# Attention in a two-layer hybrid block: two sets of queries, keys and values, and the next head pair's projections inside the current pair's units

## The chip, the cores and the metric

The kernel runs on one core of a Trainium2 chip. The metric is the device time of one execution in microseconds (us), the median of several. TensorE (PE) does the matmuls, VectorE (DVE), ScalarE (ACT) and GpSimd (POOL) the rest, SyncE (SP) and ACT issue most DMA.

## The reference

Two layers over 512 latent tokens with a prefix of 256 context tokens, width 1024. Each layer is a mixer with three branches (multi-head attention with low-rank queries and keys, a Fourier mixing, a state space), merged by gates, and a squared-ReLU MLP. What bears on the change is the attention: 8 heads, in each a query and key of 64 columns plus 32 rotated ones; the rotated key is shared by all heads.

```python
def attend(q_nope, q_rope, k_nope, k_rope, v):
    s = einsum('bqhd,bkhd->bhqk', q_nope, k_nope) + einsum('bqhr,bkr->bhqk', q_rope, k_rope)
    p = softmax(s * ATTN_SCALE, axis=-1)
    return einsum('bhqk,bkhd->bqhd', p, v)

o_attn = latent_attention(qn, qr, concat([ckn, kn]), concat([ckr, kr]), concat([cv, v]))
if update_ctx:
    co_attn = attend(cqn, cqr, ckn, ckr, cv)
```

Latent queries look at all 768 keys, context queries at the 256 context keys. Layer 0 updates the context too, layer 1 does not.

## The kernel before

Everything is float32, split into a high and a low part, so that a product is three matmuls (high by high, high by low, low by high). High parts are copies that ACT makes from PSUM, low parts are differences that DVE makes.

In each layer the attention runs as four **head pairs** (h2 = 0 to 3), each as **units** of one head and 128 queries: 12 units in layer 0 (u = 0 to 7 latent with 768 keys, u = 8 to 11 context with 256 keys), 8 in layer 1. A unit is: scores on PE (L1055), their maximum on DVE (L2076, L2080), the exponent on ACT with the row sum (L1671), reciprocal and scaling on DVE (L2088, L2092), six transposes of the probabilities on PE (L1106), and a copy of these out of PSUM on ACT (L1698). Of four units (two query blocks of both heads) PE then makes a **mixing group** with the values V, in three thirds (L1069): two groups of latent queries, and in layer 0 a third group, of one third, for the context. Scores of unit u + 2 are issued ahead of the transposes of unit u.

Each engine has an order written out by hand, in the functions pe_layer, act_layer and dve_layer; semaphores join them. PSUM holds four pairs of banks of 1024 columns: scores in pairs 0 and 1, transposed probabilities in pair 2, V and the mixed output in pair 3.

There is **one set** of queries, keys and values (kkh, kkl, qqh, qql, vv). So the next pair's projections (L926) stand at the pair's end, after its last scores: parts of the first query (project_q) at the last two units, then the rest, the second query, and the keys (project_k). DVE rotates the queries (L1842 to L1847, three operations of 512 columns for 512 queries), ACT copies the high parts (copy_query L1604, copy_keys L1600), DVE makes the low parts (L2052, L2057). Then PE does the last mixing group, scores 0 and 1 of the next pair, and V (project_v, L955). In layer 0 PE also does small products for the modulation (L590, pe_turn L600). The shared rotated key's low half is doubled by a DVE cast (L2063).

Beside the units, ACT copies the high parts of the other two branches' outputs (osh, ofh, L1690) in pair 1, and DVE makes the first three of their low parts (osl, L2098) in pair 2; the merge after pair 3 needs them. ACT copies a pair's mixed output (L1716), DVE makes its low part (L2116); V of the next pair waits for that.

Of the kernel before, what the change touches and what calls it, by code (L numbers as in the profile page):

```python
# [56 lines left out]
VALUES_PAIR = (2, 3)  # L57
# [79 lines left out]
def build(nc, A, out, book):  # L137
    ctx = ExitStack()
    with ctx:
# [86 lines left out]
        kkh = rest("kkh", 15360, [P, 2, TOK], F32R)  # L226
        kkl = (rest("kkl0", 86016, [P, TOK], F32R), at("kkl1", HREG + 27648, [P, TOK], F32R))
        qqh = rest("qqh", 49152, [P, 2, TOK], F32R)
        qql = [at(f"qql{j}", HREG + 30720 + 3072 * j, [P, TOK], F32R) for j in range(2)]
        qqt = [at(f"qqt{j}", HREG + 30720 + 3072 * j, [P, TOK]) for j in range(2)]  # L230
        vv = rest("vv", 55296, [P, TOK // P, P])
# [193 lines left out]
        kr_split = signal("kr_split")  # L425
        v_done = signal("v_done")
# [32 lines left out]
        def pair(p, n):  # L459
            return ps[:, p % 4, 0:n]  # L460

# [273 lines left out]
        def pe_layer(pe, l):  # L735
# [184 lines left out]
            def project(p, h2, block, xs, m, first, last):  # L920

                w = (t0 + pair_tile(h2)) % W_SLOTS
                hi, lo = (v[:, w, block * P:block * P + P] for v in (whi, wlo))
                for i, (ww, xx) in enumerate(((hi, xs[0]), (hi, xs[1]), (lo, xs[0]))):
                    for a, b in spans(m):
                        ins = pe.matmul(ps[:, p, a:b], ww, xx[:, a:b], start=(first and i == 0), stop=(last and i == 2))  # L926
                return ins

            def project_q(h2, j, kts=range(KQ), p=None):

                if j == 0 and kts[0] == 0:
                    wait_w(pe, t0 + pair_tile(h2))
                    if h2 == 0:
                        pe.wait_ge(z_lo.sem, z_lo.at((l, 0, KQ - 1)))
                for k in kts:
                    ins = project(j if p is None else p, h2, 5 * j + k, (zqh[:, k], zql[:, k]), n, k == 0, k == KQ - 1)
                if kts[-1] == KQ - 1:
                    if j and h2 == 0:
                        ins.then_inc(w_used.sem, w_used.mark(t0 + pair_tile(h2)))
                    else:  # L940
                        ins.then_inc(q_done.sem, q_done.mark((l, h2, j)))

            def project_k(h2, p=2):
                for k in range(KKV):
                    ins = project(p, h2, KQ + k, (zkvh[:, k], zkvl[k]), TOK, k == 0, k == KKV - 1)
                if h2:
# [4 lines left out]
            def project_v(h2, p=3):  # L951
                pe.wait_ge(vw_in[h2 % 2].sem, vw_in[h2 % 2].at((l, h2)))
                for b in range(TOK // P):
                    for k in range(KKV):
                        ins = pe.matmul(ps[:, p, b * P:b * P + P], zkv[:, k, b * P:b * P + P], vws[h2 % 2][:, k, :],  # L955
                                        start=(k == 0), stop=(k == KKV - 1), skip_group_check=True)
                ins.then_inc(v_done.sem, v_done.mark((l, h2)))
# [16 lines left out]
            for s, (what, k) in enumerate(order):  # L974
# [30 lines left out]
                elif what == "key":  # L1005
                    wait_w(pe, t0 + pair_tile(0))
                    pe.wait_ge(z_lo.sem, z_lo.at((l, 1, KKV - 1)))
                    project_k(0, p)
                elif what == "query":
                    project_q(0, k, range(KQ), p)  # L1010

            def branch(seq):
# [7 lines left out]
                elif seq == 0:  # L1020
                    pe.wait_ge(exp_ready.sem, exp_ready.at((l, 3, 2 * nq - 1)))
# [19 lines left out]
            units = [(j, b) for b in range(nq) for j in range(2)]  # L1041
            for h2 in range(4):

                def scores(u):
                    j, b = units[u]
                    if u < 2:
                        pe.wait_ge(q_lo.sem, q_lo.at((l, h2, j)))
                        pe.wait_ge(k_lo.sem, k_lo.at((l, h2, j)))
                    if u >= 2:
                        pe.wait_ge(exp_ready.sem, exp_ready.at((l, h2, u - 2)))  # L1050
                    keys = spans(TOK) if b < 4 else [(512, 768)]
                    qh, ql = (v[0:96, b * P:b * P + P] for v in (qqh[:, j], qql[j]))
                    for i, (q, k) in enumerate(((qh, kkh[:, j]), (ql, kkh[:, j]), (qh, kkl[j]))):
                        for a, e in keys:
                            ins = pe.matmul(ps[:, u % 2, a:e], q, k[0:96, a:e], start=(i == 0), stop=(i == 2))  # L1055
                    ins.then_inc(sc_done.sem, sc_done.mark((l, h2, u)))

                def mix(g, third):

                    kb = range(6) if g < 2 else range(4, 6)  # L1060
                    if third == kb[0] // 2:
                        if g == 0:
                            pe.wait_ge(v_act.sem, v_act.at((l, h2)))
                        pe.wait_ge(pt_evac.sem, pt_evac.at((l, h2, 4 * g + 3)))
                    for c in kb:
                        if c // 2 != third:
                            continue
                        for j in range(2):
                            ins = pe.matmul(ps[j * VH:(j + 1) * VH, 3, 256 * g:256 * g + 256],  # L1069
                                            vv[:, c, j * VH:(j + 1) * VH], pts[pt_slot(l, h2, g)][:, j, c, :],  # L1070
                                            start=(c == kb[0]), stop=(c == 5))
                    if third == 2:
                        ins.then_inc(pv_done.sem, pv_done.mark((l, h2, g)))

                modulation = ADA_FIRST + h2 if l == 0 else None
                if h2 == 0:
                    pe.wait_ge(g_ready.sem, g_ready.at((l, N_GATES - 1)))
                    if l:
                        pe.wait_ge(k_lo.sem, k_lo.at((l, 0, 1)))
                    project_v(0, VALUES_PAIR[l])  # L1080
                    pe.wait_ge(kr_split.sem, kr_split.at((l, "low")))
                    pe.wait_ge(k_lo.sem, k_lo.at((l, 0, 1)))
                    scores(0)
                    scores(1)
                else:
                    scores(0)
                    scores(1)
                    pe.wait_ge(ol_ready.sem, ol_ready.at((l, h2 - 1)))
                    project_v(h2)
# [1425 lines left out]
```

## Time and profile before

| | |
|---|---|
| median of 3 runs | 2196.62 us (2194.53 to 2198.16) |
| profiled execution, its own time | 2192.62 us |
| its span | 2190.8 us |
| mean granted clock of TensorE | 0.993 |
| PE busy | 2136.2 us (98%) |
| PE weight loads busy | 1778.8 us (81%) |
| DVE busy | 1260.8 us (58%) |
| ACT busy | 505.2 us (23%) |
| POOL busy | 901.6 us (41%) |

The span is what the profiler recorded of that execution; all times below are us from its start. The two attention stages lie at about 411 to 597 us (layer 0) and 1587 to 1721 us (layer 1). "Idle" is time in which an engine had nothing running, with the instruction whose end released it.

### The profile page before, as it was taken

How to read it: one execution, taken by the hardware profiler on the slowest of the kernel's cores; microseconds unless marked ns; L12 is line 12 of the kernel's file. 1: busy time of each engine (PE TensorE's matmuls, PEld its weight loads, DVE VectorE, ACT ScalarE, POOL GpSimd, SP SyncE). 2: the span in 40 equal slices, each digit the busy share in tenths (PEclk: the TensorE clock that was granted, in tenths of full speed). 3: DMA queues.
4: the chain of work that ended last, by engine and by line, in shares of the span. 5: the costliest groups of instructions: out<-in, count | busy, mean ns of one | idle time of the engine just before them, and what ended most of it. 6: DMA issues, size and time to landing. Idle time of an engine off the chain costs nothing.

```text
span 2190.8 us, 30697 instructions
## 1 busy us (share of the span) xinstructions
PE 2136.2 (98%) x12532; PEld 1778.8 (81%) x12532; DVE 1260.8 (58%) x1925; ACT 505.2 (23%) x814; POOL 901.6 (41%) x492
## 2 busy tenths in 40 slices
PE   6999999999999999999999999999999999999998
PEld 4888888766788888888888888888777787888886
DVE  7998981566664446364565424594267756353453
ACT  3115021354401220110201102312255312010010
POOL 2441442200144344443444443445411356766662
PEclk9999999999999999999999999999999999999999
DMA  7363354233363422222223254536310552322221
GB/s 279 102 139 101 119 198 130 86 115 118 134 220 113 187 103 96 68 72 93 78 87 101 72 221 169 129 126 222 118 49 21 190 180 84 115 96 96 96 97 67
DMA packets 105391, 267.81 MB, mean 122 GB/s; under 512 B 22650, under 2 KB 42490, under 8 KB 103470
## 3 DMA queue, kind: packets, MB, share of 16 engines
q1 hardware_dynamic: 68928, 190.87, 25.5%
q10 hardware_dynamic: 36334, 75.07, 10.5%
q8 instruction: 99, 1.62, 0.3%
q14 instruction: 30, 0.25, 0.0%
HBM read 227.56 MB, written 37.88 MB: 121 GB/s over the span
## 4 chain that ended last, share of the span: by engine, by line
PE 87%; DVE 9%; DMA 1%; ACT 1%; issue 1%; SPq 0%; POOL 0%; DVEq 0%; POOLq 0%; ACTq 0%
PE ps L472 66%; PE ps L1055 3%; PE ps L1069 2%; PE ps L926 2%; PE ps L1106 2%; PE ps L481 2%; PE ps L590 2%; DVE t_out L2222 2%; DVE t_in L2222 1%; PE ps L785 1%; PE ps L967 1%; PE ps L1002 1%; PE ps L487 1%; PE ps L955 1%; PE ps L915 1%
## 5 line engine op out<-in xcount | busy, mean ns | idle before, releaser
L1298 POOL TENSOR_SCALAR whi<-raw 128x1024 fp32r<-128x1024 f32 x244 | 272.6, 1117 | 1237.4 <-PE ps L472 671.6
L1301 POOL TENSOR_TENSOR wlo<-raw,whi 128x1024 fp32r<-128x1024 f32 x244 | 629.5, 2580 | 20.4
L472 PE MATMUL ps<-hh,whi 128*128 128x512 f32 (+1 forms) x1560 | 465.7, 355 | 0.3 <-DVE ada L616 0.3
L472 PE MATMUL ps<-hh,wlo 128*128 128x512 f32 (+1 forms) x1560 | 462.4, 353 | 0.0
L472 PE MATMUL ps<-hl,whi 128*128 128x512 f32 (+1 forms) x1560 | 461.7, 352 | 0.0
L472 PEld LDWEIGHTS ps<-hh,whi 128*128 128x128 f32 x1560 | 254.7, 188 | 43.7 <-ACT mr L1736 1.0
L472 PEld LDWEIGHTS ps<-hl,whi 128*128 128x128 f32 x1560 | 254.6, 188 | 43.0 <-issue 0.2
L472 PEld LDWEIGHTS ps<-hh,wlo 128*128 128x128 f32 x1560 | 254.1, 188 | 42.3
L2155 DVE SCALAR_TENSOR_TENSOR x<-ps,ada,x 128x512 f32<-128x512 f32 x120 | 75.5, 659 | 341.5 <-PE ps L472 341.4
L472 PE MATMUL ps<-midh,whi 128*128 128x512 f32 (+1 forms) x768 | 233.7, 358 | 1.8 <-DVE midl L2185 1.8
L472 PE MATMUL ps<-midh,wlo 128*128 128x512 f32 (+1 forms) x768 | 231.1, 355 | 0.0
L472 PE MATMUL ps<-midl,whi 128*128 128x512 f32 (+1 forms) x768 | 230.8, 355 | 0.0
L2181 DVE TENSOR_TENSOR ms<-mr 128x768 f32<-128x768 f32 (+1 forms) x64 | 82.0, 1280 | 181.0 <-ACT mr L1736 180.8
L2185 DVE TENSOR_TENSOR midl<-ms,midh 128x768 fp32r<-128x768 f32 (+1 forms) x64 | 168.0, 2625 | 2.4 <-DVE ms L2181 0.2
L1736 ACT ACTIVATE mr<-ps 128x768 f32<-128x768 f32 (+1 forms) x64 | 45.0, 704 | 520.1 <-PE ps L472 510.7
L472 PEld LDWEIGHTS ps<-midh,whi 128*128 128x128 f32 x768 | 126.2, 188 | 25.3 <-DVE midl L2185 3.0
L472 PEld LDWEIGHTS ps<-midl,whi 128*128 128x128 f32 x768 | 126.5, 188 | 22.0
L472 PEld LDWEIGHTS ps<-midh,wlo 128*128 128x128 f32 x768 | 125.9, 188 | 21.6
L1506 ACT ACTIVATE gt<-ps,b_gate 128x768 f32<-128x768 f32 (+1 forms) x48 | 38.2, 795 | 271.0 <-PE ps L472 259.5
L2076 DVE TENSOR_REDUCE mx<-ps 128x1 f32<-128x768 f32 (+1 forms) x80 | 67.9, 849 | 42.6 <-PE ps L1055 42.6
L1322 ACT ACTIVATE sqt<-x 128x768 f32<-128x768 f32 (+1 forms) x40 | 30.1, 759 | 200.0 <-DVE x L2155 179.9
L1698 ACT COPY pt<-ps 128x768 f32<-128x768 f32 (+1 forms) x80 | 57.4, 717 | 66.0 <-PE ps L1106 65.4
(259 smaller groups left out, 2972.2 us busy)
## 6 DMA issues: line engine op xcount, KB each, us to landing
raw<-in_w_main SPq DMA_DIRECT2D x244, 512.0 KB, 3.3
ada_gap<-in_ada_w SPq DMA_DIRECT2D x40, 512.0 KB, 10.5
ada_mixer<-in_ada_w SPq DMA_DIRECT2D x32, 512.0 KB, 4.0
g_d<-gt ACTq DMA_DIRECT2D x24, 384.0 KB, 2.4
gl<-g_d ACTq DMA_DIRECT2D x8, 1152.0 KB, 7.0
ada_first<-in_ada_w SPq DMA_DIRECT2D x16, 512.0 KB, 15.3
cout_d<-cz SPq DMA_DIRECT2D x12, 512.0 KB, 5.0
cout<-cout_d ACTq DMA_DIRECT2D x6, 1024.0 KB, 9.0
```

Of the source, the lines that this page charges most:

```text
L472: ins = pe.matmul(ps[:, p % 4, a:b], ww[:, w % W_SLOTS, kw * P:(kw + 1) * P], xx[:, kx, a:b], start=(first and i == 0 and j == 0), stop=(l ...
L481: pe.matmul(ps[:, p, a:b], ww[:, w % W_SLOTS, k * P:(k + 1) * P], hh[:, k, a:b], start=(k == 0 and ww is whi), stop=False)
L1055: ins = pe.matmul(ps[:, u % 2, a:e], q, k[0:96, a:e], start=(i == 0), stop=(i == 2))
L1298: pool.tensor_scalar(whi[:, u, :], raw[:, u % 2, :], 1.0, 0.0, ALU.mult, ALU.add).then_inc(w_split.sem, 1)
L1301: pool.tensor_tensor(wlo[:, u, :], raw[:, u % 2, :], whi[:, u, :].bitcast(F32), ALU.subtract).then_inc(w_split.sem, 1)
L1698: act.copy(pts[pt_slot(l, h2, g)][:, j, k0:6, q0:q0 + P], ps[:, 2, k0 * P:TOK].rearrange("p (k q) -> p k q", q=P)).then_inc(pt_evac.sem, p ...
L1736: act.activation(mr[:, m % 2, 0:n], pair(t % mlp_pairs(l), n), ACT.Relu).then_inc(relu_ready.sem, relu_ready.mark((l, q, m)))
L2076: dve.tensor_reduce(mx[:, c:c + 1], ps[:, u % 2, (0 if b < 4 else 512):TOK], AXX, ALU.max).then_inc(max_ready.sem, max_ready.mark((l, h2, u)))
L2155: ins = dve.scalar_tensor_tensor(x[:, m, a:b], pair(p, n)[:, a:b], ada[:, l, ada_tile(row, m), s:s + 1], x[:, m, a:b], ALU.mult, ALU.add)
L2181: dve.tensor_tensor(ms[:, m % 2, 0:n], mr[:, m % 2, 0:n], mr[:, m % 2, 0:n], ALU.mult).then_inc(msq_ready.sem, msq_ready.mark((l, q, m)))
L2185: dve.tensor_tensor(midl[:, m, 0:n], ms[:, m % 2, 0:n], midh[:, m, 0:n].bitcast(F32), ALU.subtract).then_inc(midl_ready.sem, midl_ready.ma ...
L2222: do(dve, dve.tensor_tensor(o, a, b, op), key or ("step", steps_done[0]))
```

## The change

There are **two sets** of queries, keys and values; a pair uses the set h2 % 2. PSUM is addressed by columns in one flat row of 4096. The next pair's projections move from the pair's end into its units.

- Layer 0: keys of the next pair at unit 8, its first query (512 latent columns) at unit 9, its second at unit 11, in score banks that the context units leave free. V is made at unit 1 of the own pair, and the context columns of both queries at unit 3, in a spare bank.
- Layer 1: the next pair's first query at unit 2, its second at unit 4, its keys and four of six blocks of V at unit 6; the last two blocks of V at unit 1 of the own pair.
- At the boundary PE does scores 0 of the next pair, then (layer 0) the turn and the context mixing or (layer 1) a third of the last mixing group, then scores 1. The other two thirds in layer 1 stand in units 0 and 1 of the next pair, and the output's copy and low part follow at unit 2.
- The copies and first low parts of the other branches' outputs stand in pair 3, in both layers.
- Four DMAs on ACT's queue (move_shared_keys) carry the shared rotated key to the other set; the DVE cast goes.

```diff
+        kkh = (at("kkh0", HREG, [P, 2, TOK], F32R), rest("kkh1", 15360, [P, 2, TOK], F32R))
...
+            pe.wait_ge(kr_moved.sem, kr_moved.at((l, 2)))
+            pe.wait_ge(k_lo.sem, k_lo.at((l, 0, 1)))
+            scores(0, 0)
+            scores(0, 1)
             for h2 in range(4):
...
                 for u, (j, b) in enumerate(units):
                     if u + 2 < len(units):
-                        scores(u + 2)
+                        scores(h2, u + 2)
+                    if l and h2 and u < 2:
+                        mix(h2 - 1, 1, u + 1)
                     if u >= 5 and (u - 5) % 4 < 3:
-                        mix((u - 5) // 4, (u - 5) % 4)
-                    if h2 < 3 and u >= len(units) - 2:
-
-                        pe.wait_ge(exp_ready.sem, exp_ready.at((l, h2, len(units) - 2)))
-                        project_q(h2 + 1, 0, range(u - len(units) + 2, u - len(units) + 3))
+                        mix(h2, (u - 5) // 4, (u - 5) % 4)
+                    if l == 0 and h2 and u == 1:
+                        pe.wait_ge(ol_ready.sem, ol_ready.at((l, h2 - 1)))
+                        project_v(h2, SPARE_AT[0], range(TOK // P), "last")
+                    if l == 0 and h2 and u == 3:
+                        pe.wait_ge(v_act.sem, v_act.at((l, h2, "last")))
+                        project_q(h2, 0, SPARE_AT[0] - LAT, [(LAT, TOK)], None)
+                        project_q(h2, 1, SPARE_AT[0] - LAT + CTX, [(LAT, TOK)], "tile")
+                    if l and h2 and u == 1:
+                        pe.wait_ge(v_act.sem, v_act.at((l, h2, "first")))
+                        project_v(h2, SPARE_AT[1], range(4, TOK // P), "last")
+                    if h2 < 3 and l == 0:
+                        if u == 8:
+                            project_k(h2 + 1, KEYS_AT)
+                        if u == 9:
+                            project_q(h2 + 1, 0, QUERIES_AT[0][0], [(0, LAT)], "main0")
+                        if u == 11:
+                            pe.wait_ge(exp_ready.sem, exp_ready.at((l, h2, 10)))
+                            project_q(h2 + 1, 1, QUERIES_AT[0][1], [(0, LAT)], "main1")
+                    elif h2 < 3:
+                        if u == 2:
+                            pe.wait_ge(v_act.sem, v_act.at((l, h2, "last")))
+                            wait_w(pe, t0 + pair_tile(h2 + 1))
+                            project_q(h2 + 1, 0, QUERIES_AT[1][0], [(0, LAT)], "main0")
+                        if u == 4:
+                            pe.wait_ge(q_lo.sem, q_lo.at((l, h2 + 1, "main0")))
+                            project_q(h2 + 1, 1, QUERIES_AT[1][1], [(0, LAT)], "main1")
+                        if u == 6:
+                            pe.wait_ge(exp_ready.sem, exp_ready.at((l, h2, 6)))
+                            project_k(h2 + 1, KEYS_AT)
+                            pe.wait_ge(q_lo.sem, q_lo.at((l, h2 + 1, "main1")))
+                            project_v(h2 + 1, SPARE_AT[1], range(4), "first")
                     pe.wait_ge(p_ready.sem, p_ready.at((l, h2, u)))
...
                 if h2 < 3:
-                    project_q(h2 + 1, 0, range(2, KQ))
-                    pe.wait_ge(exp_ready.sem, exp_ready.at((l, h2, len(units) - 1)))
-                    project_q(h2 + 1, 1)
-                    pe.wait_ge(pt_evac.sem, pt_evac.at((l, h2, len(units) - 1)))
-                    project_k(h2 + 1)
-                else:
-                    branch(0)
-                if l == 0:
-                    pe_turn(pe, modulation)
-                for third in range(3):
-                    if third == 2 or groups == 2:
-                        mix(groups - 1, third)
+                    scores(h2 + 1, 0)
+                    if l == 0:
+                        pe_turn(pe, modulation)
+                        mix(h2, 2, 2)
+                    else:
+                        mix(h2, 1, 0)
+                    scores(h2 + 1, 1)
+            branch(0)
...
+            def move_shared_keys():
+                act.wait_ge(w_used.sem, w_used.at(l * N_TILES + gate_tile(N_GATES - 1)))
+                act.wait_ge(kr_split.sem, kr_split.at((l, 2)))
+                act.dma_start(kkh[0][64:96, :, :].bitcast(F32), kkh[1][64:96, :, :].bitcast(F32)).then_inc(kr_moved.sem, kr_moved.mark((l, 0), 16))
+                for j in range(2):
+                    act.dma_start(kkl[0][j][64:96, :].bitcast(F32), kkl[1][0][64:96, :].bitcast(F32)).then_inc(
+                        kr_moved.sem, kr_moved.mark((l, "low", j), 16))
+                act.dma_start(kkl[1][1][64:96, :].bitcast(F32), kkl[1][0][64:96, :].bitcast(F32)).then_inc(
+                    kr_moved.sem, kr_moved.mark((l, 2), 16))
...
+                    if h2 == 3 and 1 <= u < 7:
...
+                    if l == 0 and h2 < 3:
+                        if u in (8, 9):
+                            copy_keys(h2 + 1, u - 8, KEYS_AT)
+                        if u == 10:
+                            copy_query(h2 + 1, 0, QUERIES_AT[0][0], LAT)
+                    elif h2 < 3:
+                        if u == 6:
+                            copy_keys(h2 + 1, 0, KEYS_AT)
...
                     if u + 2 < len(units):
-                        maximum(u + 2)
...
+                        maximum(h2, u + 2)
...
+                    if l and h2 < 3:
+                        if u in (2, 4):
+                            rotate_query(h2 + 1, u // 4, QUERIES_AT[1][u // 4], LAT)
+                        if u in (3, 5):
+                            low_query(h2 + 1, u // 4, QUERIES_AT[1][u // 4], LAT)
+                        if u == 7:
+                            for k in range(2):
+                                low_keys(h2 + 1, k, KEYS_AT)
+                    if l and h2 and u == 2:
+                        low_mixed(h2 - 1)
+                    if h2 == 3 and 2 <= u < 5:
...
                 if h2 < 3:
...
+                    if l == 0:
+                        rotate_query(h2 + 1, 1, QUERIES_AT[0][1], LAT)
+                        low_query(h2 + 1, 1, QUERIES_AT[0][1], LAT)
+                    maximum(h2 + 1, 0)
+                    maximum(h2 + 1, 1)
```

DVE in layer 1, the last unit of a pair and what follows it, in before. Numbers behind a name tell buffers apart; "waits" names semaphores.

```order
L2088 RECIPROCAL rsm<-sm 128x1 [waits exp_ready]
L2092 TENSOR_SCALAR pr<-pr,rsm 128x768 [waits rsum_ready]
L1842 TENSOR_TENSOR ps<-ps,rope 32x512 [waits q_done]
L1844 TENSOR_TENSOR qqt_102<-ps,rope 32x512
L1847 TENSOR_TENSOR ps<-qqt_102,ps 32x512 [waits ropes]
L1842 TENSOR_TENSOR ps<-ps,rope 32x512 [waits q_done]
L1844 TENSOR_TENSOR qqt_103<-ps,rope 32x512
L1847 TENSOR_TENSOR ps<-qqt_103,ps 32x512 [waits ropes]
L2052 TENSOR_TENSOR qql_100<-ps,qqh 96x512 [waits q_hi]
L2057 TENSOR_TENSOR kkl_97<-ps,kkh 64x768 [waits k_hi]
L2052 TENSOR_TENSOR qql_101<-ps,qqh 96x512 [waits q_hi]
L2057 TENSOR_TENSOR kkl_98<-ps,kkh 64x768 [waits k_hi]
```

DVE in layer 1, units 2 and 3 of a pair after the first (h2 = 1 or 2), in the changed kernel:

```order
L2227 RECIPROCAL rsm<-sm 128x1 [waits exp_ready]
L2232 TENSOR_SCALAR pr<-pr,rsm 128x768 [waits rsum_ready]
L2208 TENSOR_REDUCE mx<-ps 128x1 [waits sc_done]
L2211 TENSOR_SCALAR nmx<-mx 128x1 [waits max_ready]
L1949 TENSOR_TENSOR ps<-ps,rope 32x512 [waits q_done]
L1951 TENSOR_TENSOR qqt_105<-ps,rope 32x512
L1954 TENSOR_TENSOR ps<-qqt_105,ps 32x512 [waits ropes]
L2193 TENSOR_TENSOR oal<-ps,oah 128x512 [waits oh_ready]
L2227 RECIPROCAL rsm<-sm 128x1 [waits exp_ready]
L2232 TENSOR_SCALAR pr<-pr,rsm 128x768 [waits rsum_ready]
```

A query's rotation and the previous pair's output low part, which stood behind the pair's last scaling (L2092), now stand between the scaling of unit 2 and that of unit 3 (L2232).

ACT at the end of a pair in layer 1, in before:

```order
L1698 COPY pt_106<-ps 128x6x128 [waits pt_done] x2
L1604 CAST qqh<-ps 96x512 [waits ropes]
L1600 CAST kkh<-ps 64x768 [waits w_used]
L1604 CAST qqh<-ps 96x512 [waits ropes]
L1600 CAST kkh<-ps 64x768 [waits w_used]
L1716 CAST oah<-ps 128x512 [waits pv_done]
```

and in the changed kernel:

```order
L1748 ACTIVATE pr,sm<-ps,nmx 128x768 [waits pt_done,nmax_ready]
L1793 COPY pt_110<-ps 128x6x128 [waits pt_done]
L1657 CAST kkh_96<-ps 64x768 [waits w_used] x2
L1793 COPY pt_110<-ps 128x6x128 [waits pt_done]
L1672 COPY vv_107<-ps 128x512 [waits v_done]
L1748 ACTIVATE pr,sm<-ps,nmx 128x768 [waits pt_done,nmax_ready]
```

The two key copies now stand between the probability copies (pt) of units 6 and 7, and the first exponent of the next pair follows the copy of V's first four blocks.

## Rows read from the trace of the kernel before

**Rows 1.** Windows, both attention stages: us, busy time by engine, PEclk, DMA share, GB/s.

```profile
411.00:597.00 186.00, 173.42 (x1272) 128.25 (x1272) 123.11 (x246) 94.39 (x180) 17.12 (x10) 0.98 0.31 111
1587.00:1721.00 134.00, 129.60 (x814) 99.75 (x813) 92.84 (x178) 74.94 (x128) 18.07 (x11) 0.97 0.13 41
```

**Rows 2.** Waits of PE in layer 0's stage: us in total, times, longest.

```profile
PE ps L1055 <- DVE kkl L2057: 6.4, 6, 1.6
```

**Rows 3.** Windows: layer 0's third and second pair boundary, layer 1's first units.

```profile
560.00:566.00 6.00, 6.00 (x35) 5.57 (x35) 3.87 (x8) 1.49 (x3) 0.00 (x0) 0.72 0.00 0
510.00:516.00 6.00, 3.87 (x26) 2.94 (x23) 5.87 (x9) 2.44 (x4) 0.00 (x0) 1.00 0.08 23
1600.00:1609.00 9.00, 8.07 (x30) 6.77 (x31) 5.61 (x12) 5.35 (x9) 0.00 (x0) 0.62 0.23 73
```

**Rows 4.** Timeline of PE (start, us): unit 7 of pairs 0, 2, 3; a boundary; layer 1's start.

```profile
438.35 0.60 PE L1055 MATMUL ps<-kkh,qqh 96*128 96x512 f32 x2
...
530.57 0.59 PE L1055 MATMUL ps<-kkh,qqh 96*128 96x512 f32 x2
...
575.92 0.60 PE L1055 MATMUL ps<-kkh,qqh 96*128 96x512 f32 x2
...
462.67 0.51 PE L600 MATMUL ps<-early,rows_mixer 128*128 128x8 f32 x4
463.11 1.08 PE L1069 MATMUL ps<-pt,vv 128*64 128x256 f32 x8
...
1600.59 0.59 PE L1055 MATMUL ps<-kkh,qqh 96*128 96x512 f32 x2 [2.04 <-DVE qql L2052]
```

**Rows 5.** Chain that ended last, layer 1, V of pairs 1 to 3: start, us, what.

```profile
1633.89 2.69 PE ps L955 x24
...
1651.81 0.66 PE ps L1106 x6
1652.46 1.01 PE ps L1069 x8
1653.48 0.89 PE ps L926 x3
...
1655.02 4.88 PE ps L926 x24
1659.90 2.74 PE ps L1069 x24
1662.64 2.32 PE ps L1055 x12
...
1696.86 2.69 PE ps L955 x24
```

**Rows 6.** Groups of DVE, layer 1's stage: form, times, busy, mean ns, idle before.

```profile
L2076 DVE TENSOR_REDUCE mx<-ps 128x1 f32<-128x768 f32 x32 | 30.6, 957 | 11.2 <-PE ps L1055 11.2
L2092 DVE TENSOR_SCALAR pr<-pr,rsm 128x768 f32<-128x768 f32 x32 | 19.8, 620 | 1.1
L2057 DVE TENSOR_TENSOR kkl<-ps,kkh 64x768 fp32r<-64x768 f32 x8 | 7.6, 954 | 14.3 <-ACT kkh L1600 14.0
L1847 DVE TENSOR_TENSOR ps<-qqt,ps 32x512 f32<-32x512 f32 x8 | 5.6, 701 | 0.3
L2052 DVE TENSOR_TENSOR qql<-ps,qqh 96x512 fp32r<-96x512 f32 x8 | 5.4, 681 | 0.1
L2088 DVE RECIPROCAL rsm<-sm 128x1 f32<-128x1 f32 x32 | 5.0, 155 | 6.7 <-ACT pr L1671 6.7
L2063 DVE CAST kkl<-kkl 32x768 fp32r<-32x768 f32 x1 | 0.6, 551 | 0.0
```

**Rows 7.** Groups of ACT, layer 1's stage.

```profile
L1671 ACT ACTIVATE pr<-ps,nmx 128x768 f32<-128x768 f32 x32 | 29.1, 911 | 7.4 <-DVE nmx L2080 7.4
L1600 ACT CAST kkh<-ps 64x768 fp32r<-64x768 f32 x8 | 6.4, 795 | 5.8 <-PE ps L926 5.7
L1604 ACT CAST qqh<-ps 96x512 fp32r<-96x512 f32 x8 | 4.7, 582 | 11.8 <-DVE ps L1847 11.8
```

**Rows 8.** The page's DMA issues: KB each, us to landing.

```profile
g_d<-gt ACTq DMA_DIRECT2D x24, 384.0 KB, 2.4
```

More of the change, by code:

```diff
@@ L1041, in pe_layer @@
             units = [(j, b) for b in range(nq) for j in range(2)]
-            for h2 in range(4):
[L1044 to L1089, printed above, removed]
@@ new lines, in scores @@
+            def scores(h2, u):
+                j, b = units[u]
+                r = h2 % 2
+                if u == 0 and h2:
+                    pe.wait_ge(k_lo.sem, k_lo.at((l, h2, 1)))
+                    pe.wait_ge(q_lo.sem, q_lo.at((l, h2, "main0")))
+                elif u < 2:
+                    pe.wait_ge(k_lo.sem, k_lo.at((l, h2, j)))
+                    pe.wait_ge(q_lo.sem, q_lo.at((l, h2, f"main{j}")))
+                if u >= 2:
+                    pe.wait_ge(exp_ready.sem, exp_ready.at((l, h2, u - 2)))
+                elif h2:
+                    pe.wait_ge(exp_ready.sem, exp_ready.at((l, h2 - 1, len(units) - 2 + u)))
+                s0 = scores_at(l, u)
+                qh, ql = (v[0:96, j, b * P:b * P + P] for v in (qqh[r], qql[r]))
+                for i, (q, k) in enumerate(((qh, kkh[r][:, j]), (ql, kkh[r][:, j]), (qh, kkl[r][j]))):
+                    for a, e in spans(TOK) if b < 4 else [(512, TOK)]:
+                        ins = pe.matmul(flat[:, s0 + a:s0 + e], q, k[0:96, a:e], start=(i == 0), stop=(i == 2))
+                ins.then_inc(sc_done.sem, sc_done.mark((l, h2, u)))
@@ new lines, in mix @@
+            def mix(h2, g, third):
+                kb = range(6) if g < 2 else range(4, 6)
+                if third == kb[0] // 2:
+                    if g == 0:
+                        pe.wait_ge(v_act.sem, v_act.at((l, h2, "last")))
+                        if h2:
+                            pe.wait_ge(ol_ready.sem, ol_ready.at((l, h2 - 1)))
+                        if h2 and l == 0:
+                            pe.wait_ge(q_lo.sem, q_lo.at((l, h2, "ends")))
+                    pe.wait_ge(pt_evac.sem, pt_evac.at((l, h2, 4 * g + 3)))
+                for c in kb:
+                    if c // 2 != third:
+                        continue
+                    for j in range(2):
+                        ins = pe.matmul(ps[j * VH:(j + 1) * VH, 3, 256 * g:256 * g + 256],
+                                        vv[h2 % 2][:, c, j * VH:(j + 1) * VH], pts[pt_slot(l, h2, g)][:, j, c, :],
+                                        start=(c == kb[0]), stop=(c == 5))
+                if third == 2:
+                    ins.then_inc(pv_done.sem, pv_done.mark((l, h2, g)))
@@ L2061, in dve_layer @@
+            homes = [1024 * TURN[order.index(("query", j)) % 4] for j in range(2)]
             for j in range(2):
-                low_keys(0, j, TURN[order.index(("key", 0)) % 4])
-            dve.tensor_copy(kkl[1][64:96, :], kkl[0][64:96, :].bitcast(F32)).then_inc(
-                kr_split.sem, kr_split.mark((l, "low")))
+                low_keys(0, j, 1024 * TURN[order.index(("key", 0)) % 4])
             for j in range(2):
-                rotate_query(0, j, pairs[j])
+                rotate_query(0, j, homes[j], n)
@@ L2118, in split_low @@
+            for i in range(3):
+                dve.wait_ge(os_hi.sem, os_hi.at((l, 3 + i)))
+                dve.tensor_tensor(ofl[:, i, 0:n], of[:, i, 0:n], ofh[:, i, 0:n].bitcast(F32),
+                                  ALU.subtract).then_inc(os_lo.sem, os_lo.mark((l, 3 + i)))
+            dve.wait_ge(oh_ready.sem, oh_ready.at((l, 3)))
+            if l == 0:
+                modulate(3)
+            low_mixed(3)
             def split_low(m):
```

370 lines of the change are left out of this document (226 added, 144 removed).

## The prediction

> **What bounds the kernel now.** I read the windows over the two attention stages first. TensorE (PE) is the busy engine in both: 173.42 of 186.00 us in layer 0, 129.60 of 134.00 us in layer 1, at a mean granted clock of 0.98 and 0.97 [rows 1]. So a stage can give back what PE idles, 12.6 and 4.4 us, and what the clock takes, and no more: the change removes no matmul. VectorE (DVE) is at two thirds, ScalarE (ACT) at about half.
>
> Then PE's waits. In layer 0, six waits of 6.4 us in all, the longest 1.6, lie ahead of scores and end on the low halves of the keys (L2057) [rows 2]: two at each of the three boundaries between head pairs, 6.4 / 3 = 2.13 us a boundary. There PE has finished the next pair's projections and has nothing left, while DVE rotates two queries and then makes two query lows and two key lows, one behind the other. Layer 1 has no such gap: its chain runs through 24 mixing matmuls straight into the scores [rows 5]. The work that layer 0 does not have there, a mixing group of three thirds, covers the vector work.
>
> Then the clock in windows: the 6 us behind layer 0's third boundary run at 0.72, those behind the second boundary, with a gap of the same size, at 1.00, and layer 1's first units at 0.62 [rows 3], behind a gap of 2.04 us [rows 4]. The stretch behind the first boundary reads as that behind the third. So two of layer 0's three gaps of 2.13 us brought a stretch at the lower of the two levels (1.2 GHz for part of the time), at 6 x 0.28 = 1.7 us each.
>
> The changed kernel's time is measured against 2192.62 us, the time of the profiled execution; the median of the three runs shown is 2196.62, 4.0 us above, and I add that at the end. 0.2% is 4.4 us.
>
> **The change part by part, layer 0.** From unit 7 of pair 0 to unit 7 of pair 3 there are 575.92 - 438.35 = 137.57 us, and the last of the three periods is 45.35 [rows 4]. That one holds a boundary gap and a slow stretch, but no copies or lows of the other branches' outputs (the L1690 and L2098 work of pairs 1 and 2): 45.35 - 2.13 - 1.7 = 41.5 us of its own. Over the three, 137.57 - 3 x 41.5 - 3 x 2.13 - 2 x 1.7 = 3.3 us are then those copies and lows.
> After the change keys and the first query are ready long before the boundary: projected at units 8 and 9, copied and split beside units 10 and 11. The second query is not: it is projected at unit 11, the last. From its end, DVE rotates (3 x 0.70), ACT copies 0.58, DVE makes the low 0.68 [rows 6, 7], with handovers 3.5 us. PE has a context unit's transposes (two blocks of six, a third of 0.66), scores of 1.16, the turn, 463.11 - 462.67 = 0.44 [rows 4], and one mixing third of 1.01 [rows 5]: 2.8. So scores 1 wait 0.7. The new pair's first maximum stands on DVE behind that low: 3.5 + maximum 0.96 + its scaling, one column as the reciprocal's 0.16, + exponent 0.91 [rows 6, 7] = 5.5, with handovers 5.6; PE is through scores 1 at 3.5 + 1.16 = 4.7: another 0.9. A period becomes 41.5 + 1.6 = 43.1, three make 129.3: **-8.3**. The copies and lows of pairs 1 and 2 all go to pair 3. There DVE has no rotations for a next pair, but PE has no projections to fill with either. The bounds are 0 and the 3.3 of before; I take half, **+1.6**. Layer 0: **-6.7**.
> The price assumes that the moved waits hide: V of the pair at unit 1 waits for the previous pair's output low, which DVE makes at unit 0, and two whole units of scores are queued on PE ahead of it.
>
> **Layer 1.** From the V projection of pair 1 to that of pair 3 there are 1696.86 - 1633.89 = 62.97 us [rows 5]. PE's own work in a pair, from the chain: V 2.69, eight scores of 1.16 (half of 2.32), eight transposes of 0.66, three thirds of 1.01 and three in 2.74, projections 2 x 0.89 + 4.88 [rows 5] = 29.7. So before has 62.97 - 59.4 = 3.6 us over, and that is the same copies and lows, since the boundary has no gap. What the change puts in:
> (a) *Boundary.* Keys are projected at unit 6, then PE does V for four blocks 2.69 x 4/6 = 1.8, transposes 0.7, a third 1.0, transposes 0.7 [rows 5]: ready for the next pair's scores after 4.2. ACT's key copies stand behind the probability copy of unit 6, which waits for those transposes: 1.8 + 0.7, then that copy and two key copies, 768 columns and 0.80 each [rows 7], the second key low 0.95 [rows 6]: 5.85, with handovers 6.0. **1.8 us** idle, three times, 5.4. The mixing group that covered this in before is split: one third goes behind scores 0 and two into the next pair.
> (b) *Unit 3.* The first query is projected at unit 2. On DVE its rotation (3 x 0.70), and in pairs 1 and 2 the previous pair's output low (512 columns, as the query low's 0.68), now stand ahead of unit 3's reciprocal 0.16 and scale 0.62 [rows 6]: 3.6 to 3.7 us after the projection. PE has transposes 0.66 and scores 1.16, 1.8 less the overlap of their ends, to fill it with, say 1.65: **2.0** idle in pairs 1 and 2, 1.3 in pair 0, none in pair 3: 5.3.
> (c) Unit 5 has the same for the second query, but with a third of the mixing as cover: 0.3 x 3 = 0.9.
> (d) The copies and lows in pair 3: half of 3.6, **+1.8**; bounds 0 and 3.6.
> Together 5.4 + 5.3 + 0.9 + 1.8 - 3.6 = **+9.8**. Neither wait had a counterpart in before, where rotations stood at the pair's end behind all eight scales. The bound below is nothing for (a) and (b), if ACT or DVE run ahead of where I put them; above, the waits cost what they are.
>
> **Starts and DMA.** DVE's cast of the shared key low (0.55 [rows 6]) goes, four ACT-queue transfers take its place, and their issue stands ahead of the first key copies. In layer 0 I set it at 0: ACT loses what DVE gains. In layer 1 the gap of 2.04 [rows 4] ends on DVE, whose lows start with the keys; I take **-0.35**, the cast less a part of that issue, between bounds of -0.55 and +0.5. Scores wait for the transfers (kr_moved). The nearest transfer of that queue, g_d, takes 2.4 us to land [rows 8]; the V projection of 2.69 and two copies and lows lie between, so I cost this at nothing; without that cover it would be under 2.4 us, twice. The load of the next V weights moves on ACT's queue by a unit or two and has most of a pair to land: nothing. SP's weight order is unchanged.
> Sum: -6.7 + 9.8 - 0.35 = **+2.7 us** at the present clock, the two slow stretches of layer 0 removed and the one at layer 1's start kept.
>
> **The clock.** After the change there are nine waits of 1.3 to 2.0 us in new places: three boundaries in layer 0 (0.7 and 0.9 close together), three boundaries and three units 3 in layer 1. In before, of four gaps of 2.04 to 2.13 us three were followed by a slow stretch and one was not [rows 3, 4]. The nine are shorter, so I let two of nine be followed by 1.7 us: **+3.4**.
> The Trainium skill, "TensorE: Matmul & The Clock Gate", section "A second HAM failure mode: psum-queue depth-cycling", describes a kernel whose frequent small PE idles between groups of matmuls made the clock swing between its two levels, at a loss of throughput. The rows agree in part: one gap of 2.13 us left the clock at 1.00. By the skill's case all nine would count, which is rival 3.
> **Forecast: 2192.6 + 2.7 + 3.4 = 2198.7 for an execution like the profiled one, 2202.7 as a median**, slower by 0.3%.
>
> **Rivals.**
> 1. *Gains and losses cancel, the clock stays.* No new slow stretch: +2.7, 2199.3 as a median, within 0.2%. For it: the new gaps are shorter than any that was followed by one. Against it: three of four of the longer ones were.
> 2. *Faster: layer 1's two waits do not form.* The deciding points: probabilities of unit 3 ready within 1.7 us of the query projection's end, and key lows within 4.2 us of the key projection's. Then 10.7 us of (a) and (b) go, and +2.7 becomes -8.0: 2188.6. For it: layer 0's pattern shows that filling a boundary works, and PE's modelled ends make its own units uncertain by some tenths. Against it: DVE and ACT work in the order written, and the sums 3.6 and 6.0 come from durations that repeat within a few per cent.
> 3. *Every wait ends in a slow stretch*: +2.7 + 9 x 1.7 = +18.0, 2214.6. Against it: the gap at 1.00 [rows 3].
>
> **Chances.** Forecast 0.42, rival 1 0.25, rival 2 0.22, rival 3 0.11. Range: 2188 to 2213. It takes in half of rival 2, rival 1, and four more slow stretches or the upper bounds of the moved copies (3.5 us together) on top of the forecast; it leaves out rival 3 and the lower half of rival 2. Faster by over 0.2% is rival 2, 0.22; within 0.2% is rival 1, 0.25; slower is the rest, 0.53. Slower cases hold most of the chance; their own range is 2201 to 2215, and the range above spans both signs.
>
> **What would show it.** Right: in layer 0 no wait on the key lows, one of 0.7 on the query low at each boundary, and periods near 43.1; in layer 1 waits of 1.8 ahead of a pair's first scores, ended by the key low, and of 2.0 ahead of unit 3's transposes, ended by the scale. Wrong: layer 1's stage not longer than 134 us, or layer 0's shorter by far more or less than 6 us, or slow stretches behind none or all of the new waits.

## The result and the profile after

The changed kernel takes 2214.7 us, the median of 6 runs (2208.96 to 2218.48), beside 2195.57 us before (6 runs, 2193.57 to 2198.16): 1.0084 times as long, 95% interval 1.0067 to 1.0100. Slower, as forecast, but by 19.1 us and not by 6.1, and 1.7 us above the range. The profiled execution after took 2214.1 us (span 2212.3), 21.5 more than that of before, and the comparisons below are between these two.

The windows of the two attention stages in the changed kernel (columns as in [rows 1]):

```profile
411.00:598.00 187.00, 174.17 (x1269) 128.63 (x1268) 125.97 (x257) 93.05 (x183) 16.64 (x10) 0.97 0.32 113
1591.00:1740.00 149.00, 130.10 (x806) 97.53 (x805) 92.30 (x177) 74.85 (x131) 17.06 (x10) 0.97 0.12 40
```

PE's busy time is what it was (174.17 beside 173.42, 130.10 beside 129.60), at about the same mean clock. Layer 1's stage is 15 us longer, and nearly all of that is PE's idle time, 18.9 us in place of 4.4. The waits of PE there say for whom (us in total, times, longest):

```profile
PE ps L1162 <- DVE pr L2232: 8.4, 9, 2.0
PE ps L1080 <- DVE kkl L2187: 5.2, 3, 1.7
PE ps L1080 <- DVE qql L2159: 2.1, 1, 2.1
PE ps L1080 <- ACT pr L1748: 1.4, 2, 1.2
PE ps L972 <- issue: 1.3, 1, 1.3
```

The second row is the boundary: three waits of 1.73 for the second key low (1.8 each were forecast). The first holds unit 3 (5.4 us in three waits) and unit 5 (1.2 in three); its other three, 1.21, 0.45 and 0.24, lie in the last pair, behind the moved lows, and at the stage's first unit. Boundary and units are seen one by one in PE's timeline of pair 1, where the idle time stands in brackets:

```profile
1635.20 0.62 PE L1080 MATMUL ps<-kkh,qqh 96*128 96x512 f32 x2 [1.73 <-DVE kkl L2187]
...
1655.74 0.87 PE L1162 MATMUL ps<-early,pr 128*128 128x128 f32 x6 [1.99 <-DVE pr L2232]
1662.87 0.88 PE L1162 MATMUL ps<-early,pr 128*128 128x128 f32 x6 [0.38 <-DVE pr L2232]
1673.06 0.62 PE L1080 MATMUL ps<-kkh,qqh 96*128 96x512 f32 x2 [1.73 <-DVE kkl L2187]
```

Pair 0 has 1.39 at unit 3 and pair 2 again 1.99. In layer 0 the same view shows, at the start and at the first boundary and in the units behind it:

```profile
424.93 0.62 PE L1080 MATMUL ps<-kkh,qqh 96*128 96x512 f32 x2 [2.64 <-DVE qql L2159]
...
468.10 0.59 PE L1080 MATMUL ps<-kkh,qqh 96*128 96x512 f32 x2 [0.99 <-issue]
...
470.13 0.62 PE L1080 MATMUL ps<-kkh,qqh 96*128 96x512 f32 x2 [0.73 <-ACT pr L1748]
...
473.79 2.94 PE L972 MATMUL ps<-vw,zkv 128*128 128x128 f32 x24 [0.50 <-DVE oal L2193]
...
486.81 0.87 PE L1162 MATMUL ps<-early,pr 128*128 128x128 f32 x6 [1.26 <-DVE pr L2232]
```

The waits on the key lows [rows 2] are gone; the two of the forecast, 0.7 and 0.9, came as 0.99 and 0.73 (the first is put down to "issue": DVE's query low ended just ahead of it). Two more, at V and at unit 4, were not in it, nor the 2.64 at the start. Windows with the granted clock (the third number from the end), for the stretch behind that start and those behind layer 1's first two boundaries:

```profile
425.00:437.00 12.00, 11.66 (x44) 9.82 (x45) 7.28 (x16) 6.46 (x11) 0.00 (x0) 0.57 0.04 11
1636.00:1648.00 12.00, 12.00 (x63) 7.98 (x62) 6.52 (x14) 3.68 (x7) 0.00 (x0) 0.72 0.05 12
1674.00:1680.00 6.00, 6.00 (x31) 3.79 (x29) 2.80 (x6) 1.56 (x3) 0.00 (x0) 0.72 0.06 22
```

A window of 12 us at 0.57 loses 12 x 0.43 = 5.2 us to the clock. The other two lose 12 x 0.28 = 3.4 and 6 x 0.28 = 1.7, 10.3 in all; those of before [rows 3], with the one not shown there, 6.8.

Where the first scores come late is told by the chain of layer 1's start (start, us, what):

```profile
1591.33 0.70 ACT gt L1563
1592.04 0.33 ACTq L1566
...
1592.49 1.38 ACTq L1682
...
1593.90 0.61 ACTq L1684
...
1594.54 0.62 ACTq L1684
...
1595.18 0.61 ACTq L1686
...
1595.84 0.80 ACT kkh L1657
```

The four transfers' issue holds ACT for 3.3 us ahead of the first key copy; a gate's transfer just ahead (L1566) takes 0.33.

All 21.5 us, by marks in the two timelines: from the first key projection to the first scores (start), from there to the end of the last mixing group (stage), and what lies between and after. Times are in us.

| | forecast | before | after | difference |
|---|---|---|---|---|
| layer 0, start | 0 | 12.75 | 13.97 | +1.2 |
| layer 0, stage | -6.7 | 172.39 | 172.88 | +0.5 |
| layer 1, start | -0.35 | 11.08 | 12.68 | +1.6 |
| layer 1, stage | +9.8 | 120.15 | 135.63 | +15.5 |
| new slow stretches | +3.4 | | in the stages | |
| ahead of, between and behind the stages | 0 | | | +2.7 |

### The profile page after: what moved, and what is told of

Its sections match the earlier page's. It is cut to its first block, busy times and chain, and to the rows that moved or that the text cites. A ratio compares the mean times of both kernels' runs of the same rounds, so it can differ in the third digit from the quotient of the medians.

```text
span 2212.3 us, 30758 instructions
## 1 busy us (share of the span) xinstructions
PE 2140.5 (97%) x12532; PEld 1777.4 (80%) x12532; DVE 1262.1 (57%) x1935; ACT 503.9 (23%) x820; POOL 901.2 (41%) x492
## 4 chain that ended last, share of the span: by engine, by line
PE 85%; DVE 10%; ACT 1%; DMA 1%; issue 1%; SPq 0%; POOL 0%; ACTq 0%; DVEq 0%; POOLq 0%
PE ps L490 66%; PE ps L1080 3%; PE ps L944 2%; PE ps L1098 2%; PE ps L499 2%; PE ps L1162 2%; DVE t_in L2387 2%; DVE t_out L2387 2%; PE ps L608 2%; PE ps L803 1%; PE ps L985 1%; PE ps L505 1%; PE ps L1020 1%; PE ps L972 1%; PE ps L933 1%
## 5 line engine op out<-in xcount | busy, mean ns | idle before, releaser
L2350 DVE TENSOR_TENSOR midl<-ms,midh 128x768 fp32r<-128x768 f32 (+1 forms) x64 | 176.2, 2754 | 2.2
## 6 DMA issues: line engine op xcount, KB each, us to landing
ada_first<-in_ada_w SPq DMA_DIRECT2D x16, 512.0 KB, 15.5
```

The source lines that it names most:

```text
L2350: dve.tensor_tensor(midl[:, m, 0:n], ms[:, m % 2, 0:n], midh[:, m, 0:n].bitcast(F32), ALU.subtract).then_inc(midl_ready.sem, midl_ready.ma ...
```

## The experiments

The first four ran together, with 21 runs of the kernel before beside them. Three take one suspected cost away each; the fourth takes all three. What an edit is worth is the difference of two ratios to the kernel before, each from runs side by side with it; the trace behind each is of one execution.

**Transfers behind the key copies.**

```diff
-                    move_shared_keys()
                     for j in range(2):
                         copy_keys(0, j, 1024 * p)
+                    move_shared_keys()
```

> The four transfers of the shared key are issued behind the two first key copies on ACT, in both layers. Theory: their issue (2.45 us in layer 0, 3.3 in layer 1 on the trace of the changed kernel) delays the key copies, and so the first scores, one for one: first scores 2.5 us earlier in layer 0 (the gap of 2.64 ahead of them gone) and 3.3 earlier in layer 1, together -5.8 us; if the slow stretch of 10 us behind layer 0's gap comes from that gap, 5.1 more, -10.9. Rival: the transfers' landing sets the first scores, then they are issued later still and the start is no earlier, or up to 1.6 us later: 0 to +3.

Median 2206.21 us (10 runs), 1.0047 times before (1.0032 to 1.0062), where the changed kernel was at 1.0084: -8 us. The starts fell from 13.97 to 12.62 and from 12.68 to 10.34, together 3.7 us, not 5.8: the issue begins while PE is still projecting the keys (in layer 1 that part was hidden anyway), and in layer 0 the query projections end last once the issue is out of the way. Layer 0's gap fell to 1.46 and the slow stretch behind it is gone:

```profile
424.00:438.00 14.00, 11.57 (x79) 8.86 (x80) 11.73 (x24) 11.08 (x18) 0.52 (x1) 1.00 0.05 19
```

So the issue cost 3.7 us, and the gap that it made some 5 more by the clock: the traces of the next two kernels, which keep this gap at 2.64 and 2.81 us, have a slow stretch behind it too. The rival, the landing, falls: issued later, the transfers still land in time.

**V behind the transposes at layer 1's boundary.**

```diff
                         if u == 6:
...
                             project_k(h2 + 1, KEYS_AT)
-                            pe.wait_ge(q_lo.sem, q_lo.at((l, h2 + 1, "main1")))
-                            project_v(h2 + 1, SPARE_AT[1], range(4), "first")
...
                     ins.then_inc(pt_done.sem, pt_done.mark((l, h2, u)))
+                    if l and h2 < 3 and u == 6:
+                        pe.wait_ge(q_lo.sem, q_lo.at((l, h2 + 1, "main1")))
+                        project_v(h2 + 1, SPARE_AT[1], range(4), "first")
```

> Layer 1: PE makes V's four blocks behind the transposes of unit 6, not ahead of them. Theory: the boundary wait of 1.73 us is ACT's key copies standing behind the probability copy of unit 6; they start 1.8 us earlier, PE's own work up to the scores is the same, so the three waits on the key low fall to 0.1 or less: -4.9 us. Rival (the wait is DVE's own chain, or the clock makes up the loss): the wait stays over 1 us, or the time falls by under 2 us.

1.0061 (1.0038 to 1.0084), median 2208.91 of 4 runs: -5 us, though this interval overlaps that of the changed kernel, so that the trace has to carry the reading. PE's waits in layer 1's stage have no row on the key low left:

```profile
PE ps L1160 <- DVE pr L2233: 8.2, 8, 2.0
PE ps L1080 <- DVE qql L2160: 2.1, 1, 2.1
PE ps L972 <- issue: 1.3, 1, 1.3
```

The stage took 129.26 us in place of 135.63. The 1.8 us of V were the whole of the boundary wait: ACT's copies stood behind a copy that stood behind V.

**The scale ahead of the rotation.**

```diff
+                    if l and h2 < 3 and u in (3, 5):
+                        rotate_query(h2 + 1, u // 4, QUERIES_AT[1][u // 4], LAT)
+                        low_query(h2 + 1, u // 4, QUERIES_AT[1][u // 4], LAT)
                     if u + 2 < len(units):
                         maximum(h2, u + 2)
...
-                        if u in (2, 4):
-                            rotate_query(h2 + 1, u // 4, QUERIES_AT[1][u // 4], LAT)
-                        if u in (3, 5):
-                            low_query(h2 + 1, u // 4, QUERIES_AT[1][u // 4], LAT)
```

> Layer 1: DVE scales the probabilities of units 3 and 5 ahead of the query's rotation, and makes the query's low right behind the rotation. Theory: the waits of 1.39, 1.99 and 1.99 us at unit 3 and 0.38 three times at unit 5 go (6.5 us); the second projection then waits about 0.6 for the first query's low, three times: -4.7 us. Rival: the wait only changes its place (the maxima stand behind rotation and low, so the exponents come later): under 1.5 us of gain.

1.0052 (1.0036 to 1.0069), median 2207.53 of 6 runs: -7 us, where the two intervals just touch. The waits on the scale fell from 8.4 us to 1.7, and 0.5 us of new waits on the query low came:

```profile
PE ps L1080 <- DVE kkl L2187: 5.2, 3, 1.7
PE ps L1080 <- DVE qql L2159: 2.1, 1, 2.1
PE ps L1162 <- DVE pr L2232: 1.7, 2, 1.2
...
PE ps L944 <- DVE qql L2159: 0.5, 2, 0.3
```

The two waits of the forecast are each shown, then, by the other's row staying.

**All three.** No edit but these three.

> The three edits together. Theory: they add, -5.8 - 4.9 - 4.7 = -15.4 us at the same clock, to about 2199, and to 2194 if the slow stretch at layer 0's start goes too. Rival (the slow stretches, not the waits, carry the loss, and come wherever a gap is left): the sum falls short by 5 us or more, with half-rate stretches in the trace as many as in the changed kernel.

0.9987 (0.9975 to 1.0000), median 2193.28 of 10 runs, beside 2194.29 before: some 21 us off the changed kernel, where the three alone make 8 + 5 + 7 = 20. Layer 1's stage takes 120.79 in the profiled execution, and the whole of it ran at full clock:

```profile
1589.00:1721.00 132.00, 126.41 (x806) 95.30 (x806) 92.87 (x177) 75.12 (x131) 18.07 (x10) 1.00 0.15 46
```

So the three explain the loss, and the new arrangement then only equals the old. The rival, that slow stretches come wherever a gap is left, falls for this stage: it has gaps of 1.29 and 1.20 us left.

**Layer 0 and the last pair too.** On top of the three; and, the other way round, the kernel before with one part of the change alone, the late copies and lows.

```diff
+                    if l == 0 and h2 and u == 0:
+                        dve.wait_ge(oh_ready.sem, oh_ready.at((l, h2 - 1)))
+                        modulate(h2 - 1)
+                        low_mixed(h2 - 1)
+                    if l == 0 and h2 and u == 4:
+                        rotate_ends(h2, SPARE_AT[0])
                     if u + 2 < len(units):
                         maximum(h2, u + 2)
...
-                    if l and h2 and u == 2:
+                    if l and h2 and u == (2, 2, 2, 3)[h2]:
                         low_mixed(h2 - 1)
-                    if h2 == 3 and 2 <= u < 5:
-                        i = u - 2
+                    if h2 == 3 and 0 <= u - (6, 5)[l] < 3:
+                        i = u - (6, 5)[l]
...
+                        maximum(h2 + 1, 0)
                         low_query(h2 + 1, 1, QUERIES_AT[0][1], LAT)
-                    maximum(h2 + 1, 0)
+                    else:
+                        maximum(h2 + 1, 0)
```

> On top of the three edits: in layer 0 the output low ahead of unit 2's maximum (waits of 0.5, 0.5 and 0.7 us at V), the rotation of the context queries behind unit 4's scale (1.26, 0.20 and 1.08 us), the new pair's first maximum ahead of the second query's low (0.99 and 0.75, three times); in pair 3 of both layers the first three lows of the other branches' outputs from unit 5 (layer 1) or 6 (layer 0) on, and layer 1's output low one unit later (1.20 and 0.45 us). Theory: these are what remains of the losses, some 6 to 8 us of PE's waits, of which 5 to 7 go: 2187 beside 2193.3 of the three edits. Rival (with PE at 97% busy by its modelled ends the waits left are only apparent, its own work fills the stage): under 2 us.

0.9987 (0.9976 to 0.9997), median 2191.24 of 12 runs, beside 2193.54 before: the same ratio as with the three edits, so by the times the rival holds and 5 to 7 us did not come. The profiled execution, at 2184.15 the fastest of the 12, shows some of it: layer 0's stage went from 170.64, with one slow stretch of 1.7, to 166.31 with none, so 2.6 us by waits, and layer 1's from 120.79 to 119.96. PE's timeline has waits of 1.43 and 0.91 at each of layer 0's boundaries, in place of 0.99 and 0.75: the last of the edits took more than it gave, which a later kernel undoes.

For the kernel before, ACT's copies move from pair 1 and DVE's first lows from pair 2:

```diff
-                    if h2 == 1 and u < 6:
+                    if h2 == 3 and u < 6:
...
-                    if h2 == 2 and u < 3:
+                    if h2 == 3 and 0 <= u - (6, 5)[l] < 3:
+                        i = u - (6, 5)[l]
...
```

> The kernel before, with only the copies and lows of the other branches' outputs moved to pair 3 (copies at units 0 to 5, first lows at units 5 to 7 of layer 1 and 6 to 8 of layer 0). Theory A (as in the prediction: they cost 3.3 us in pairs 1 and 2 of layer 0 and 3.6 in layer 1, and half of that in pair 3): -3 to -4 us of the two stages. Theory B (in layer 1 they cost only the three waits of 0.45 to 0.51 us that PE has there, since the rest of the 3.6 is PE's own work, taken too short): layer 1's stage between first scores and merge 0 to 1.5 us shorter, at the same clock.

0.9989 (0.9978 to 1.0000), median 2191.71 of 12 runs, so 1.8 us. Layer 1's stage took 118.03 in place of 120.15, but its slow stretch cost 10 x 0.17 = 1.7 and not 3.4:

```profile
1599.00:1609.00 10.00, 8.57 (x40) 6.71 (x41) 7.04 (x16) 6.67 (x11) 0.00 (x0) 0.83 0.20 66
```

At the same clock that is 0.4 us, as theory B has it. The prediction had moving these copies and lows to the last pair give 3.6 - 1.8 = 1.8 us in layer 1. In layer 0, all three boundaries were followed by slow stretches here (two of three in before), 6 x 0.28 + 8 x 0.43 + 6 x 0.28 = 6.8 us of loss in place of 3.4. So the stage's 173.28 beside 172.39 is 2.5 us less at the same clock, somewhat more than the 3.3 - 1.6 = 1.7 that was taken.

**The order at layer 0's boundary, and the starts.** The first of these kernels undoes the last edit above. The second adds:

```diff
-            for j in range(2):
-                rotate_query(0, j, homes[j], n)
-            for j in range(2):
-                low_query(0, j, homes[j], n)
-            maximum(0, 0)
-            maximum(0, 1)
+            rotate_query(0, 0, homes[0], n)
+            low_query(0, 0, homes[0], n)
+            rotate_query(0, 1, homes[1], n)
+            maximum(0, 0)
+            low_query(0, 1, homes[1], n)
+            maximum(0, 1)
```

> As the kernel before it, but at layer 0's boundary the second query's low stands ahead of the new pair's first maximum again. Theory: that part of the earlier edit took more than it gave (waits of 1.43 and 0.91 us at each boundary in place of 0.99 and 0.75): layer 0 shorter by 1 to 1.8 us than with the maximum first, in the stage between its first scores and the merge. Rival: the two orders only exchange one wait for the other: within 0.5 us.

> On top, at both layers' starts DVE makes the first query's low right behind its rotation, and the first maximum ahead of the second query's low. Theory: the gap ahead of the first scores (1.46 and 1.30 us) and the one behind scores 1 (1.22 and 1.20 us), neither followed by half-rate clock, are DVE's order alone: first scores 2 to 3 us earlier and units 1 to 1.5 us earlier in each layer, -2 to -3 us in all, to 2187 or below. Rival: the V projection ends too late for the earlier scores, or the second query's low now makes scores 1 wait as long: under 0.5 us.

The first: 0.9973 (0.9963 to 0.9984), median 2189.22 of 12 runs beside 2194.31 before. It beats both kernels, by 5 and 24 us. Its layer 0 took 167.81 us with two slow stretches of 1.7, so 164.4 at full clock beside the 166.31 with the maximum first: 1.9, a little over the 1 to 1.8 expected.

The second: 1.0003 (0.9994 to 1.0012), median 2195.18. The theory fell: 6 us lost by an edit that made the first scores come 1.7 and 1.3 us earlier (10.96 in place of 12.62, 9.01 in place of 10.33). The rival had one half of it: scores 1, which need the second query's low, came 1.6 and 1.4 us later. The clock was in neither. PE's timelines show what it did, first without, then with the edit, layer 0's start:

```profile
424.19 0.59 PE L1080 MATMUL ps<-kkh,qqh 96*128 96x512 f32 x2 [1.46 <-DVE qql L2160]
...
427.73 0.61 PE L1080 MATMUL ps<-kkh,qqh 96*128 96x512 f32 x2 [1.22 <-ACT pr L1749]
```

```profile
429.53 0.58 PE L1080 MATMUL ps<-kkh,qqh 96*128 96x512 f32 x2 [3.07 <-DVE qql L2160]
431.23 1.01 PE L1080 MATMUL ps<-kkh,qqh 96*128 96x512 f32 x2 [0.31 <-ACT pr L1749]
```

Two gaps became one, 3.07 us long, and in layer 1 likewise one of 2.52. The clock windows behind them, again without and with:

```profile
430.00:442.00 12.00, 11.74 (x95) 8.44 (x97) 9.71 (x24) 8.59 (x16) 0.00 (x0) 1.00 0.24 89
...
1606.00:1614.00 8.00, 8.00 (x46) 6.52 (x45) 6.63 (x15) 4.55 (x8) 0.00 (x0) 1.00 0.00 0
```

```profile
430.00:442.00 12.00, 11.69 (x61) 9.50 (x64) 8.27 (x19) 7.56 (x15) 0.00 (x0) 0.72 0.00 1
...
1606.00:1614.00 8.00, 8.00 (x35) 7.12 (x35) 5.13 (x12) 4.03 (x8) 0.00 (x0) 0.65 0.00 0
```

12 x 0.28 + 8 x 0.35 = 6.2 us, the whole loss: the gaps' sum hardly changed (2.9 to 3.4 us in layer 0, 2.8 to 3.0 in layer 1), their arrangement did.

## Why the prediction was right and wrong

**Right: the direction, and layer 1's two waits**, in place, releaser and size (1.73 for 1.8, 1.99 and 1.39 for 2.0 and 1.3, 0.38 for 0.3). In the trace of each edit the wait aimed at is gone and the other stays. Rival 2, that they would not form, falls. Rival 3 named nearly the measured time, 2214.6, by luck, for a reason that did not hold: two of the nine waits, not all, were followed by slow stretches.

**Wrong: the size**, 6.1 for 21.5 in the profiled executions. Four steps failed.

*The credit of 3.6 us in layer 1*, "that is the same copies and lows", failed. It came from PE's own work of 29.7 us a pair, added up from single durations, against periods read from the chain. The windows [rows 1] already left no room for it: 4.4 us of idle in the whole stage, 2.04 of them at the start. The waits of PE in the stage before show what the lows did cost there:

```profile
PE ps L1106 <- DVE pr L2092: 1.7, 4, 0.5
```

Three of these four, 0.51, 0.45 and 0.45, lie beside the lows in pair 2: 1.4 us. Without them the two periods of the prediction make (62.97 - 1.4) / 2 = 30.8 us a pair. In the changed kernel the last pair has waits of 0.23, 1.21, 0.45 and 0.24, 2.1 us where 1.8 were taken. So the move cost 0.7 us of waits where the sum had a gain of 1.8: 2.5 us, and PE's busy time in the stage rose by 0.5. The kernel before with late copies gained 0.4.

*The starts*, 0 and -0.35, came as +1.2 and +1.6: 3.2 us. The issue of the four transfers was set off against the removed cast, without a duration of its own; it takes 2.5 and 3.3 us of ACT ahead of its key copies, and moving it gave back 3.7. What the prediction hoped of the cast is then seen: 12.62 and 10.34 are 0.1 and 0.7 less than before.

*The clock*, 10.3 us in place of 6.8. Layer 0's slow stretches were to go with the boundary gaps, and they did, 3.4 us; but the start's gap grew from 1.6 to 2.64 us and brought one of 5.2 that was not in the sum. Of the nine waits two were followed by a slow stretch, as taken, with 3.4 and 1.7 for 1.7 each; that of layer 1's start, which was kept in the sum, was not there. What follows a gap differs from execution to execution. The gaps of 2.13 us in before, with which the prediction compared, are two waits each, of 1.56 and 0.57.

*Waits taken as hidden in layer 0.* V's wait for the output low, which the prediction assumed hidden, was 0.50, 0.49 and 0.69. The rotation of the context queries, ahead of unit 4's scale just as in layer 1, was not priced at all. By itself it cost 0.20 (pair 2); in pair 1 it was 1.26, as the scale behind it ran 1.07 us longer beside POOL (last section). Together 3.1 us. Pair 3 has 1.08 there and 0.31 behind it, but one moved low of 0.96 stands ahead of each of these scales, so this belongs to the +1.6 that was priced. From scores 1 of one pair to scores 1 of the next there are 45.2 and 44.1 us where 43.1 were forecast, 43.4 in both without the waits at V and unit 4. The stage is 7.2 us above the forecast: 5.2 by the clock, 3.1 by these waits, less 1.1 in terms that the runs don't tell apart.

A wait of 1.20 for the first exponent at layer 1's start, 0.34 in before, adds 0.9 to that stage. The remaining 2.7 us lie outside the two stages, 2.8 behind layer 1's attention and -0.1 ahead of it; one wait there on DVE of 1.1 us is new, the rest is open. These terms, 3.0 for the credit, 3.2, 3.5 for the clock, 2.0 in layer 0, 0.9 and 2.7, make 15.3 of the 15.4 us that the forecast missed.

## What to carry to other kernels

Work moved from a gap into a loop that feeds the busiest engine is not free because its engine has time: price the queue that it is put into, entry by entry, up to the next result that the busy engine waits for, and the issue of a transfer as an entry too. Here swapping neighbours in three of those queues gave back 21 us, all that the change had lost. A stage's idle time and its lost clock are the upper bound for what can be given back; a credit worked out from summed durations has to fit into it. And one long gap can cost more than two short ones of the same sum, by the clock that follows.

## What the runs showed of the hardware

- What the clock does behind a gap depends on more than its length. Slow stretches (granted clock at its lower level) right behind PE's gaps, counted over all ten traces:

| gap | followed by a slow stretch |
|---|---|
| 2.5 to 3.1 us, at a layer's start | 5 of 5 |
| 2.0 to 2.1, at layer 1's start | 4 of 5 |
| 1.56 and 0.57, layer 0's boundary in before and before with late copies | 5 of 6 |
| 1.73, layer 1's boundary | 6 of 9 |
| 2.0, layer 1's unit 3 | 2 of 6 |
| 0.99 and 0.74, layer 0's boundary | 6 of 21 |
| 1.3 to 1.6 and 1.2, within 4 us, at a layer's start | 0 of 10 |

At a layer's start a gap of 2.5 us or more was always followed by one, and two shorter gaps never. At layer 0's boundary still shorter ones were at times: this window lies behind the first boundary of the kernel with only the transfers moved, behind waits of 0.99 and 0.73 us. What decides it there stays open.

```profile
466.00:472.00 6.00, 5.27 (x24) 4.38 (x23) 4.47 (x10) 4.05 (x8) 0.00 (x0) 0.72 0.07 22
```

The Trainium skill, "TensorE: Matmul & The Clock Gate", section "A second HAM failure mode: psum-queue depth-cycling", tells of a kernel whose clock swung between its two levels as PE idled briefly but often between groups of matmuls. These traces agree in part: of the pairs of waits of 0.99 and 0.74 us 6 in 21 were followed by a slow stretch, but with the three edits, layer 1's stage, with nine waits of 0.23 to 1.29 us left, ran wholly at 1.00.

- A DVE scale that takes 0.62 us took 1.69 beside POOL's splitting of a weight tile, which the change had moved into the units (DVE's row, and POOL's at the same time):

```profile
485.07 1.69 DVE L2232 TENSOR_SCALAR pr<-pr,rsm 128x768 f32<-128x768 f32 x1
```

```profile
483.96 2.37 POOL L1358 TENSOR_TENSOR wlo<-raw,whi 128x1024 fp32r<-128x1024 f32 x1
```

It is most of the 1.26 us at unit 4 of pair 1. The same was seen in all five traces in which this scale coincided with that subtraction of POOL's, 1.67 to 1.69 us each time (the changed kernel and the first four experiments). In the later kernels the tile's splitting fell beside rotations instead, which took their usual 0.70, and the scale took 0.62. In layer 1 a scale and POOL's copy of a tile began within 0.05 us of each other, and one or the other was stretched: the scale to 1.48 to 1.50 us in three traces, and in the kernel with the low first the copy, to 1.48 in place of 1.05.
